# Residual weights ahead of the row maxima: VectorE order in the differential-attention heads

**Trace summary.** One profiled execution on the slowest core, in us unless ns is written; L12 is line 12 of the kernel. 1 busy time (PEld: TensorE's weight loads), 2 busy tenths in 40 slices (PEclk: granted clock), 3 DMA queues, 4 the chain that ended last, 5 costly groups with the idle time before them and its releaser, 6 DMA issues.

```text
span 2426.0 us, 28432 instructions
## 1 busy us (share of the span) xinstructions
PE 2334.8 (96%) x10284; PEld 1896.1 (78%) x10284; DVE 1275.7 (53%) x1752; ACT 751.3 (31%) x1014; POOL 184.5 (8%) x121
## 2 busy tenths in 40 slices
PE   4999999999999999899999999999999999999997
PEld 2567778877878778688888888888888888888885
DVE  7979999885656643543333333333333333333354
ACT  3233333334444522332231221221221221322232
POOL 0013223222222100000000000000000000000000
PEclk9999899999999999899999999999999999999998
DMA  9957877852222423222223222222222222232222
GB/s 372 384 206 272 275 256 258 281 179 78 78 78 78 139 96 99 74 96 95 96 94 104 93 98 95 95 96 100 98 95 95 95 95 99 91 103 95 95 87 96
DMA packets 90628, 328.22 MB, mean 135 GB/s; under 512 B 10064, under 2 KB 10576, under 8 KB 89936
## 3 DMA queue, kind: packets, MB, share of 16 engines
q1 hardware_dynamic: 89568, 326.41, 39.3%
q10 hardware_dynamic: 1008, 1.13, 0.2%
HBM read 323.31 MB, written 4.19 MB: 135 GB/s over the span
## 4 chain that ended last, share of the span: by engine, by line
issue 59%; PE 29%; DVE 9%; ACT 2%; DMA 0%; POOL 0%; DVEq 0%; SPq 0%; POOLq 0%; ACTq 0%
PE bank L391 8%; PE bank L392 8%; PE bank L395 8%; DVE ada_sb L875 4%; DVE w_lo L868 2%; PE bank L498 1%; DVE prob L875 1%; PE bank L464 1%; PE bank L414 1%; ACT w_hi L623 1%; DMA xy<-x_t 0%; PE bank L443 0%; ACT L697 0%; PE bank L444 0%; PE bank L489 0%
## 5 line engine op out<-in xcount | busy, mean ns | idle before, releaser
L391 PE MATMUL bank<-act_hi,w_hi 128*128 128x512 f32 x2112 | 841.9, 399 | 16.3 <-DVE act_lo L920 7.8
L392 PE MATMUL bank<-act_lo,w_hi 128*128 128x512 f32 x2112 | 832.7, 394 | 0.0
L623 ACT ACTIVATE w_hi<-raw 128x1024 fp32r<-128x1024 f32 x392 | 414.3, 1057 | 931.7 <-PE bank L395 882.0
L868 DVE TENSOR_TENSOR w_lo<-raw,w_hi 128x1024 fp32r<-128x1024 f32 x392 | 493.3, 1258 | 356.9 <-ACT w_hi L623 342.3
L395 PE MATMUL bank<-act_hi,w_lo 128*128 128x512 f32 x2112 | 521.7, 389 | 0.0
L391 PEld LDWEIGHTS bank<-act_hi,w_hi 128*128 128x128 f32 x2112 | 403.4, 191 | 109.4 <-issue 21.9
L392 PEld LDWEIGHTS bank<-act_lo,w_hi 128*128 128x128 f32 x2112 | 403.3, 191 | 85.1 <-issue 1.7
L395 PEld LDWEIGHTS bank<-act_hi,w_lo 128*128 128x128 f32 x2112 | 396.5, 188 | 82.3
L391 PE MATMUL bank<-u_hi,w_hi 128*128 128x512 f32 x1024 | 399.9, 391 | 0.0
L392 PE MATMUL bank<-u_lo,w_hi 128*128 128x512 f32 x1024 | 398.7, 389 | 0.0
L1232 DVE SCALAR_TENSOR_TENSOR xy<-bank,modr,xy 128x512 f32 (+1 forms) x144 | 108.1, 751 | 432.5 <-PE bank L395 432.5
(11 more groups left out here) (130 smaller groups left out, 1221.1 us busy)
## 6 DMA issues: line engine op xcount, KB each, us to landing
raw<-weights SPq DMA_DIRECT2D x400, 512.0 KB, 3.3
ada_sb<-ada SPq DMA_DIRECT2D x172, 512.0 KB, 5.0
prob<-ada SPq DMA_DIRECT2D x20, 512.0 KB, 6.6
xy<-x_t SPq DMA_DIRECT2D x16, 512.0 KB, 5.9
out<-rows_out SPq DMA_DIRECT2D x4, 1024.0 KB, 6.4
decay_sb<-decay SPq DMA_DIRECT2D x7, 256.0 KB, 4.5
silu_c<-c_row SPq DMA_DIRECT2D x1, 1024.0 KB, 5.6
rot_sb<-rot ACTq DMA_DIRECT2D x2, 256.0 KB, 6.9
```

The source lines that it names most:

```text
L391: pe.matmul(acc[:], stationary, hi, start=first, stop=False)
L392: pe.matmul(acc[:], stationary, lo, start=False, stop=False)
L623: nc.scalar.activation(w_hi[:, w], raw[:, r], ACT.Copy).then_inc(hi_ready, 1)
L868: nc.vector.tensor_tensor(w_lo[:, w], raw[:, r], w_hi[:, w].bitcast(F32), ALU.subtract).then_inc(lo_ready, 1)
```

**Old kernel.**

| what | value |
| --- | --- |
| time, median of 3 runs (lowest to highest) | 2427.79 us (2427.64 to 2428.07) |
| the profiled execution: its own time / span of its records | 2428.07 / 2426.0 us |
| TensorE (PE) busy, whole span | 2334.8 us, 96% |
| VectorE (DVE) / ScalarE (ACT) busy, whole span | 1275.7 us, 53% / 751.3 us, 31% |
| `rest_w` (L868), mean of 392 | 1258 ns |
| `round_w` (L623), mean of 392 | 1057 ns |
| PE busy in each 40 us from 555 to 795 us | 40.00 us |
| PE busy, 515 to 555 us and 795 to 835 us | 34.34 us and 38.34 us |
| granted TensorE clock, 515 to 555 us / 555 to 835 us | 0.87 / 1.00 |

**Reference program.**

```python
h = modulate(rms_norm(x, norm1_w), sh1, sc1)
proj = h @ w_in
# differential head, per 128-row block of queries, components 0 and 1
s = jnp.einsum('bhcqd,bhckd->bhcqk', qb, k) * scale      # d = 64
s = jnp.where(mask, s, -jnp.inf)
p = jax.nn.softmax(s, axis=-1)
a = p[:, :, 0] - lam * p[:, :, 1]
y = jnp.einsum('bhqk,bhkd->bhqd', a, v)                  # v: 128 wide
y = y * lax.rsqrt(jnp.mean(y * y, -1, keepdims=True) + GN_EPS) * diff_subln_w * (1 - lam_init)
x = x + gate1 * (concat(y_ret, y_dif) @ w_out)
```

**Patch.** In the loop of the differential heads, and in the copy of it beside the output projection, the two row-maximum steps `tops1` and `tops2` move behind the `rest_w` of the same slot. Nothing is added or removed, and the other engines' programs stay as they are.

```diff
             def head_dif(h, s0):
 
                 for j in range(6):
-                    if j == 0:
-                        tops1(h - 1)
-                    if j == 1:
-                        tops2(h - 1)
                     if j == 3:
                         diff_strips(h - 1)
                     rest_w(s0 + (j + 1))
                     if j == 0:
+                        tops1(h - 1)
                         rest_v(h - 1)
                     if j == 1:
+                        tops2(h - 1)
                         if isinstance(h, int) and h == NRET + 1:
                             finish_ret(h - 2)
                         else:
@@
             for j in range(8):
+                if j < 7:
+                    rest_w(Count(C_OUT + j + 1))
                 if j == 0:
                     tops1(hp)
                 if j == 1:
                     tops2(hp)
-                if j < 7:
-                    rest_w(Count(C_OUT + j + 1))
-                if j == 1:
                     finish_dif(hp - 1)
                     factors(hp)
```

**Forecast.** The prediction took TensorE to bound the differential heads and added 6.8 us for six steady heads, 1.15 for the first and 1.3 for the last: about 9 us, 2437 us. Alternatives: near 2431 us, or above the sum if the clock fell.

**After the run.** Change in run time: +0.57%.

The changed kernel takes 2441.05 us (median of 5 runs, 2439.40 to 2443.55) against 2427.79 us: slower by 0.57%, ratio 1.0057 with a 95% interval of 1.0045 to 1.0068. The span of its profiled execution is 2439.8 us, 13.8 us longer. TensorE's busy time moved little, from 2334.8 to 2337.9 us; the other 10.7 us are idle time. Only VectorE's order differs between the two programs.

A forecast was written before the change was run, and what follows sets the result against it.

The forecast's parts named there:

- What bounds the stretch: Differential heads: TensorE bounds them, with no gap in the six steady ones.
- The rival near 2431 us: Second wait does not form, first mostly hides in 1.1 us of slack; end heads and tenths per steady head remain; no chance given.
- The first wait in a steady head: TensorE at the second scores waits about 0.7 us for the widest block's second exponential, as maxima start 1.7 us later.
- The second wait, ahead of the turn: Second maxima slip about 3 us, the combination ends near 625.6, and TensorE waits another 0.4 us to turn the result.
- A steady head: Both TensorE waits together add about 1.1 us in each of six heads, given as 6.8 us.
- The first head: TensorE already waits 5.66 us for the exponentials, so the whole remainder, 1.15 us, is added.
- The last head: Second scores start when the exponentials end: about 1.1 us plus perhaps 0.2 us later, counted as 1.3 us.
- No gain from an earlier remainder: The remainder comes 1 to 4 us earlier, worth nothing, as no TensorE wait in this stretch ends with it.
- The risk above the sum: A longer gap might lower TensorE's clock, 0.87 around the 5.66 us gap, putting the time above the sum; no size given.

**Why the prediction had the right cause and too small a size.**

The main cause of the slowdown: the first row maxima stand behind the next chunk's remainder, so the exponentials of the widest block are late and TensorE waits for them, about 1.2 us in every steady differential head. (The remainder is the low part of a weight chunk, made by `rest_w`; first and second scores are those of the two wide and of the two narrow query blocks; the turn is TensorE's transpose of the combined probabilities.) With the first maxima alone put back the kernel took 2428.42 us against 2426.83 us beside it, not told apart, and the steady heads took 40.13 us as before; with the second maxima alone put back it still took 2438.28 us.

- *What bounds the stretch.* Forecast: TensorE has no gap in the steady heads, so any wait is added time. Right: a steady head went from 40.13 to 41.78 us, and both new waits are TensorE's. The rival near 2431 us, with the first wait mostly hidden in the slack and no second one, did not come about.
- *The first wait in a steady head, forecast 0.7 us.* The cause was right, the size was not; this is the term that failed. From first to second scores TensorE took 7.10 us before and 8.34 us after, 1.24 us more. The forecast let the remainder hold up the maxima for about 1.2 us and took over the 0.56 us that the negation of the maxima lasted before. Both now ran beside the four GpSimd operations that refine the previous head's inverse root, and took longer: the maxima followed the remainder's start by 1.40 us (1.15 us undisturbed), and the negation took 0.85 us (0.17 us undisturbed). With three of the four GpSimd operations left out and the fourth kept clear, the same stretch took 7.41 us, 0.31 us more than before: the order alone costs less than the forecast, the neighbours 0.93 us.
- *The second wait, ahead of the turn, forecast 0.4 us.* It was 0.32 us, with 0.09 us more behind the turn. With the second maxima put back both were gone, and a steady head took 41.36 us.
- *A steady head, forecast 1.1 us.* It was 1.65 us: 0.69 us for the order, measured with the collisions taken away (a head of 40.82 us), and 0.96 us for the collisions. Over six heads the forecast of 6.8 us fell 3.1 us short. (Six times 1.1 us is 6.6 us, not 6.8; this decides nothing.)
- *The first head, forecast 1.15 us.* The wait grew from 5.66 to 6.80 us, as said, but the net was 0.6 us. Both gaps left TensorE at 0.50 of full speed, 1.2 GHz, until about 535 us, and behind the longer gap less work fell into that stretch: from second scores to turn it took 15.33 us instead of 15.88 us.
- *The last head, forecast 1.3 us.* It was 1.9 us: first to second scores took 10.36 us instead of 8.81 us, 1.55 us more and not 1.1, because the remainder met a refinement operation here too (1.63 us, and the maxima 1.55 us behind its start). Second scores to turn took 0.31 us more, not 0.2.
- *No gain from an earlier remainder.* Right: no wait of TensorE in the steady heads ended with it, before or after.
- *The risk above the sum.* The forecast put it on the clock around the long gap. The clock did add 1.5 us in the profiled execution, but behind another gap, after the heads. The four profiled kernels with late first maxima all show such a fall there, and of the three with early ones one does; where it falls differs between executions, so how much of the measured 13.3 us it makes is not settled. The time, 2441.05 us, lies 4.0 us above the forecast of 2437 us. In the profiled execution the steady heads account for 3.1 us of the shortfall, the last head for 0.6 us and the clock behind the heads for 1.5 us, while the first head took back 0.55 us.

The Trainium skill, SBUF — State Buffer, section "Who interferes with whom", says that a VectorE instruction with two SBUF inputs contends with a GpSimd instruction that reads SBUF, that the port pair they share is an exclusive lock, and that the order of issue decides who blocks. The traces agree: the remainder, which reads `raw` and `w_hi`, took 1.23 us alone and 2.31 us when it started 0.07 us after a GpSimd operation of 1.29 us; where the remainder was first, the GpSimd operation took 2.15 us. In a steady head this rule bears on the remainder, 0.25 us of the 0.96 us. The larger part, 0.68 us, is the negation, which has one SBUF input; that it waits for its GpSimd neighbour is read from the traces alone: 0.85 us beside a refinement operation, 0.17 us wherever GpSimd was idle.

With the refinement merely held until the first maxima were done, the first wait fell to 0.24 us, but the kernel still took 2442.03 us: the last refinement operation then met the remainder ahead of the second maxima, which lasted 2.31 us, and TensorE waited 1.23 us ahead of the turn.

**What to carry to other kernels.**

On an engine that works in program order, an operation that nobody waits for yet should not stand ahead of the head of a chain that the bounding engine waits for, even where that chain seems to have a microsecond of slack. When an operation is moved, lay its new time span beside those of its new neighbours on other engines, here GpSimd's beside VectorE's: durations taken from the old place hold only for the old neighbours. A collision that is moved off one chain can land on the next, so follow it to the end of the stage before counting the gain.

**What the runs showed of the hardware that had not been expected.**

A negation of four numbers in each partition took 0.17 us with GpSimd idle, and 0.56 or 0.85 us where it started during a GpSimd operation; it ended within 0.1 us of that operation's end. Small as it is, it paid the neighbour's whole remaining time.

Gaps of the same length left TensorE at either level of its clock. The windows of the two kernels around the gap behind the last head (busy us of PE, PEld, DVE, ACT, POOL; then the granted clock; last the DMA share and GB/s), before and after:

```profile
853.00:855.00 2.00, 1.47 (x7) 0.89 (x5) 0.93 (x2) 0.81 (x1) 1.00 (x1) 1.00 0.00 0
855.00:857.00 2.00, 0.00 (x0) 0.00 (x0) 2.00 (x3) 0.63 (x1) 0.00 (x0) 1.00 0.00 0
857.00:859.00 2.00, 1.70 (x7) 1.43 (x8) 0.25 (x1) 0.00 (x0) 0.00 (x0) 1.00 0.36 53
```

```profile
867.00:869.00 2.00, 0.00 (x0) 0.00 (x0) 1.97 (x4) 0.63 (x1) 0.00 (x0) 1.00 0.00 0
869.00:871.00 2.00, 1.35 (x3) 1.16 (x4) 0.59 (x1) 0.00 (x0) 0.00 (x0) 0.61 0.25 29
871.00:873.00 2.00, 2.00 (x6) 1.52 (x6) 0.00 (x0) 0.00 (x0) 0.00 (x0) 0.54 0.83 311
```

The ends of that gap and of the next one on TensorE's timeline, before and after:

```profile
857.30 0.50 PE L391 MATMUL bank<-act_hi,w_hi 128*128 128x512 f32 x1 [2.83 <-DVE act_lo L1193]
...
862.21 0.49 PE L391 MATMUL bank<-act_hi,w_hi 128*128 128x512 f32 x1 [0.99 <-DVE xy L1232]
```

```profile
869.65 0.80 PE L391 MATMUL bank<-act_hi,w_hi 128*128 128x512 f32 x1 [2.84 <-DVE act_lo L1191]
...
876.04 0.49 PE L391 MATMUL bank<-act_hi,w_hi 128*128 128x512 f32 x1 [0.99 <-DVE xy L1229]
```

Both gaps last 2.8 us. Behind the one the clock stayed at 1.00, behind the other it fell to 0.5 for a few microseconds, and the same work took 6.39 us instead of 4.91 us. The changed kernel with the first maxima put back showed such a fall in its trace as well (0.83 from 850 to 860 us) and was no slower than the kernel before beyond the interval; in the same trace the clock behind the 5.7 us gap of the first head was higher (0.83 from 515 to 535 us against 0.75), and second scores to turn took 14.25 us there instead of 15.88 us. With the second maxima put back, a fall lay in the last head, where second scores to turn took 14.38 us. The executions of the kernel before ranged from 2425.05 to 2429.99 us, so a difference of 1 us between two kernels here needs many runs, and the lengths of the steady heads, where the clock stayed at 1.00, are the firmer evidence.
